# Two placements moved in a two-block transformer kernel: one chunk's transposes within a group of feed-forward products, and the loads of the second block's parameters

## The edit

Two things move. In the first pair of each feed-forward (p is 0) TensorE's `turn` of chunk 6 goes from behind M3 to behind M5, ahead of M6; ScalarE's `turned` goes ahead of its high part of M7, and VectorE's ahead of its low part of M7. And `load_params2`, 28 small DMAs, goes from GpSimd's queue (where it stood behind the last mixer of the first block) to SyncE's queue, into the last feed-forward of the first block, behind the last tile of chunk 2.

```diff
--- before.py
+++ after.py
@@ -504,9 +504,13 @@
                         for key, blocks in (("w_branch", (2, 3, 0, 1, 4, 5, 6, 7)), ("w_out", range(KB))):
                             for c in blocks:
                                 load_tile(sp, t, a[key][lay][c * P:(c + 1) * P, :])
+
+                    def between(last=lay == LAYERS - 1 and half == 1):
+                        if last:
+                            load_params2(sp)
                     load_ffn(sp, t, first["ffn"], f"f{half}", lay, kmajor(a["ffn_w_gate"][lay, half]),
                              kmajor(a["ffn_w_up"][lay, half]), a["ffn_w_down"][lay, half],
-                             (first["mix"], lay) if half == 1 else None, before, lambda: None)
+                             (first["mix"], lay) if half == 1 else None, before, between)
                     before = (first["ffn"], f"f{half}", lay, 1)
                 assert t.k == T1
             for lay in range(LAYERS):
@@ -905,12 +909,12 @@
                 if p == 0:
                     pe.wait_ge(ff[2].sem, ff[2].at(f"{tag}.sl1"))
                 product("M5", sum_part(1, 1), True)
+                if p == 0:
+                    turn(PLAIN - 1)
                 pe.wait_ge(ff[1].sem, ff[1].at(f"{tag}.m1s.{p}"))
                 product("M6", sum_part(0, 0))
                 pe.wait_ge(ff[1].sem, ff[1].at(f"{tag}.m5s.{p}"))
                 product("M3", sum_part(1, 0))
-                if p == 0:
-                    turn(PLAIN - 1)
                 pe.wait_ge(ff[1].sem, ff[1].at(f"{tag}.u2s.{p}"))
                 product("M7", sum_part(0, 1))
                 product("M2", x_part(4, 0), True)
@@ -1636,11 +1640,11 @@
                 kept(m1s, "M1", "m1s", p)
                 hi(p, "M3")
                 kept(m5s, "M5", "m5s", p)
+                if p == 0:
+                    turned(c - 1)
                 hi(p, "M7")
                 kept(u2s, "M6", "u2s", p)
                 hi(p, "M2")
-                if p == 0:
-                    turned(c - 1)
                 hi(p, "M4")
                 t.k += PAIR_SLOTS
                 e.wait_ge(ff[2].sem, ff[2].at(f"{tag}.c12.{p}"))
@@ -3013,7 +3017,6 @@
                 t.k = FFN_TILES
                 low(e, t, T1 - 2 * FFN_TILES + 2, nc.gpsimd)
             e.wait_ge(first["mix"][2].sem, first["mix"][2].at("mc3"))
-            load_params2(e)
             ok(p_.memset(tmask[:], 0.0))
             fill(tmask[:], [[1, P]], 0, -1, ALU.is_ge, NEG)
             ok(p_.memset(levels[:], 0.0))
```

## The program it belongs to

```python
D_MODEL = 1024; SEQ = 256; DEPTH = 2; D_FF = 2816

def swiglu(h, w_gate, w_up, w_down):
    return (jax.nn.silu(h @ w_gate) * (h @ w_up)) @ w_down

def first_block(x, ...):
    for layer in range(DEPTH):
        x = x + 0.5 * swiglu(rmsnorm(x, norm_g[layer, 0]), ffn_w_gate[layer, 0], ffn_w_up[layer, 0], ffn_w_down[layer, 0])
        x = x + hybrid_mixer(rmsnorm(x, norm_g[layer, 1]), ...)
        x = x + 0.5 * swiglu(rmsnorm(x, norm_g[layer, 2]), ffn_w_gate[layer, 1], ffn_w_up[layer, 1], ffn_w_down[layer, 1])
    return x

def second_block(x, ...):
    for i in range(DEPTH):
        f = swiglu_ffn(rmsnorm_2(x, ffn1_norm_pre[i]), ffn1_w_in[i], ffn1_w_out[i])
        x = x + 0.5 * rmsnorm_2(f, ffn1_norm_post[i])
...
```

## Where the time went without the edit

| | before |
|---|---|
| time, median of 3 | 2618.01 us (2617.86 to 2618.59) |
| profiled execution: time, span | 2618.59 us, 2616.8 us |
| PE busy | 2584.4 us (99%) |
| PEld busy | 2239.9 us (86%) |
| DVE busy | 1801.2 us (69%) |
| ACT busy | 1554.9 us (59%) |
| POOL busy | 849.9 us (32%) |
| chain that ended last | PE 88%; ACT 4%; SPq 3%; DVE 2%; DMA 2% |
| DMA | 447.20 MB, mean 171 GB/s |

### One profiled run, no edit

How to read it: one execution, slowest core, us unless ns; L and a number is a source line. 1 busy time by engine, 2 the same in 40 slices (tenths; PEclk the granted TensorE clock), 3 DMA queues, 4 the chain that set the end, 5 groups by cost and what they waited for, 6 DMA issues and landing times.

```text
span 2616.8 us, 42862 instructions
## 1 busy us (share of the span) xinstructions
PE 2584.4 (99%) x16554; PEld 2239.9 (86%) x16554; DVE 1801.2 (69%) x2641; ACT 1554.9 (59%) x2202; POOL 849.9 (32%) x443
## 2 busy tenths in 40 slices
PE   9999999999999999999999999999999999999999
PEld 7888998888888998888889999988878899999787
DVE  6873645876863745876876787368768767873686
ACT  5655665656565655656565745665655657456655
POOL 0007672000017675000008754810100187548100
PEclk9999999999999999999999999999999999999999
DMA  9546548547545548548548732585485387425752
GB/s 287 178 132 178 145 152 252 172 152 242 182 131 176 145 161 252 181 136 251 180 111 191 172 83 82 175 252 180 134 257 178 98 202 161 86 78 186 241 185 97
DMA packets 349931, 447.20 MB, mean 171 GB/s; under 512 B 30398, under 2 KB 239296, under 8 KB 349728
## 3 DMA queue, kind: packets, MB, share of 16 engines
q1 hardware_dynamic: 347984, 442.80, 56.8%
q10 hardware_dynamic: 816, 1.21, 0.1%
q0 software_dynamic: 928, 0.45, 0.1%
HBM read 443.31 MB, written 1.05 MB: 170 GB/s over the span
## 4 chain that ended last, share of the span: by engine, by line
PE 88%; ACT 4%; SPq 3%; DVE 2%; DMA 2%; issue 1%; DVEq 0%; ACTq 0%
PE PS L610 27%; PE PS L612 26%; PE PS L611 26%; SPq L403 1%; PE PS L863 1%; ACT wp L634 1%; DMA ring<-in_ffn_w_up_dram 1%; PE PS L1284 1%; DMA ring<-in_ffn_w_in_dram 1%; PE PS L1357 1%; DVE wp L642 1%; ACT xh L1494 1%; SPq L431 1%; PE PS L1347 1%; PE PS L1087 1%
## 5 line engine op out<-in xcount | busy, mean ns | idle before, releaser
L642 POOL TENSOR_TENSOR wp<-ring,wp 128x1024 fp32r<-128x1024 f32 (+2 forms) x332 | 786.0, 2385 | 1480.1 <-ACT wp L634 1479.7
L634 ACT ACTIVATE wp<-ring 128x1024 fp32r<-128x1024 f32 x712 | 746.7, 1054 | 558.5 <-PE PS L610 370.0
L642 DVE TENSOR_TENSOR wp<-ring,wp 128x1024 fp32r<-128x1024 f32 x380 | 459.4, 1221 | 198.5 <-ACT wp L634 198.1
L610 PE MATMUL PS<-wp,xh 128*128 128x512 f32 (+2 forms) x1440 | 567.2, 394 | 3.9 <-DVE wp L642 2.3
L612 PE MATMUL PS<-wp,xl 128*128 128x512 f32 (+2 forms) x1440 | 557.7, 387 | 0.0
L611 PE MATMUL PS<-wp,xh 128*128 128x512 f32 (+2 forms) x1312 | 506.9, 386 | 0.0
L610 PE MATMUL PS<-xh,wp 128*128 128x256 f32 x1536 | 444.8, 290 | 0.1
L612 PE MATMUL PS<-xh,wp 128*128 128x256 f32 x1536 | 434.4, 283 | 0.0
L611 PE MATMUL PS<-xl,wp 128*128 128x256 f32 x1536 | 434.3, 283 | 0.0
L610 PE MATMUL PS<-wp,hh 128*128 128x512 f32 x832 | 329.1, 396 | 5.9 <-ACT W L1623 5.9
L610 PEld LDWEIGHTS PS<-wp,xh 128*128 128x128 f32 x1440 | 270.5, 188 | 68.3 <-issue 8.9
(11 more groups left out here) (354 smaller groups left out, 3526.3 us busy)
## 6 DMA issues: line engine op xcount, KB each, us to landing
ring<-in_mix_w_in_dram SPq DMA_DIRECT2D x256, 256.0 KB, 3.8
ring<-in_ffn_w_in_dram SPq DMA_DIRECT2D x224, 256.0 KB, 3.6
ring<-in_ffn_w_down_dram SPq DMA_DIRECT2D x176, 256.0 KB, 3.6
ring<-in_w_in_dram SPq DMA_DIRECT2D x176, 256.0 KB, 3.0
ring<-in_ffn_w_out_dram SPq DMA_DIRECT2D x176, 256.0 KB, 3.8
W<-in_ffn_w_in_dram SPq DMA_DIRECT2D x64, 512.0 KB, 7.0
ring<-in_ffn_w_gate_dram SPq DMA_DIRECT2D x112, 256.0 KB, 3.2
ring<-in_ffn_w_up_dram SPq DMA_DIRECT2D x112, 256.0 KB, 4.0
```

Source lines behind the costliest of these rows:

```text
L610: first_ = mm(o, w[0], x[0], start=start, stop=False, skip_group_check=True)
L634: act_(dst, src, ACT.Copy).then_inc(hi_ready, 1)
L642: (engine or v_).tensor_tensor(dst, src, part_views(t, wh)[0], ALU.subtract).then_inc(lo[t.slot()], 1)
```

## On the chip

The kernel now needs 0.60% more time.

| | before | after |
|---|---|---|
| time, median | 2617.94 us (2616.59 to 2618.59, 4 runs) | 2633.42 us (2632.61 to 2635.04, 4 runs) |
| ratio, 95% interval | | 1.0060 (1.0043 to 1.0078) |
| span of the profiled execution | 2616.8 us | 2631.2 us |
| PE busy | 2584.4 us | 2583.8 us |

What follows compares the result with a forecast made beforehand. TensorE is busy in 99% of the span, so what counts is whether the moved work delays it. 2618.0 + 3.6 (transposes) + 5 (parameter loads) = 2626.6 us, between 2621.0 and 2631.0.

Steps and rivals of the forecast that it cites:

- lands some 4 us later: First weight tile of chunk 3, issued at 1029 behind the loads, lands some 4 us later; TensorE gets it at 1035.
- the prediction's own 10 us, 4 us and 5 us: Chunk 3's first tile: 10 us issuing 28 loads on SyncE, landing some 4 us after issue, 5 us lost once.
- the parameter term: 28 parameter loads on SyncE's queue ahead of chunk 3's first tile: TensorE gets it late, 5 us lost, once.
- The transposes: Ahead of M6 they wait for VectorE's gated product of chunk 6: +0.45 us a time, 8 times, +3.6 us.
- 1.2 less 0.4 less 0.3 us: M6 starts 1.2 us later; given back: 0.4 us transposes behind M3, some 0.3 us pause and restart around M3, M7.
- The rival that was named: Without GpSimd's issues tiles ahead of chunk 3 land earlier, 1.5 us pauses go, SyncE's stall hidden: 2620; within 0.2% had 0.19.

## Afterwards

### Why the prediction was wrong

**The outcome.** The change costs 15.5 us (ratio 1.0060, 1.0043 to 1.0078) where 8.6 us were forecast, 2633.4 us where at most 2631.0 were allowed. The direction was right, the size was not. The main cause is that the parameter loads, put on SyncE's queue in front of the weight tiles of chunk 3, lie in a backlog on few DMA engines, so that the next tile lands late and TensorE stands still for 11.3 us. With these loads moved alone the kernel took 2632.15 us against 2618.44 us, 13.7 us over before, with a wait of 12.8 us at that tile.

**The step that failed: "lands some 4 us later".** The prediction priced the 28 loads by their issuing alone: 10 us of SyncE, then a tile that lands 4 us after its issue, as if nothing lay in front of it, 5 us lost. The issuing was near right: 8.8 us in the changed kernel. But the tile landed 11.7 us after its issue. Meanwhile the DMA engines together were busy with the tiles behind it (a DMA share of 1.09 at 1028), and then only about one of 16 was (0.08 at 1032). The runs separate the two causes, issuing and backlog:

| parameter loads on SyncE's queue | SyncE held | longest wait of ScalarE for the tile | over before |
|---|---|---|---|
| all 28, 441 KB | 9.1 us | 15.0 us | 13.7 us |
| the 4 largest, 344 KB | 2.1 us | 10.5 us | 8.8 us |
| the 24 small, 97 KB | 7.5 us | 3.9 us | 0.5 us (not to be told from 0) |
| all, split so that they spread | 10.6 us | 7.2 us | 5.2 us |

Four loads that hold SyncE for 2 us cost 8.8 us; twenty-four that hold it for 7.5 us cost next to nothing. With the same bytes split, so that each load divides by 16 (or is of 15 or 12 rows), 10.6 us of issuing remain, the tile lands 4.4 us after its issue, and the loss is 5.2 us. These are the prediction's own 10 us, 4 us and 5 us: they hold for loads that leave no backlog. So bytes on few engines bring the greater part, and the issuing adds to it. In the changed kernel the DMA share while the loads are issued is 0.07 at 29 GB/s, about one engine of 16; all 441 KB at that rate would be 15 us (an estimate, were one engine to carry them all), and ScalarE's wait for the tile ended 20.6 us after the first of the loads was issued (1017.28 to 1037.90).

The Trainium skill has the rule behind it, in "DMA: Bandwidth & Descriptors", section "Why a DMA increments its semaphore by 16 and not by 1": a DMA is spread over the largest number of engines, up to 16, that divides the slowest dimension of both its sides, and a queue of SyncE or ScalarE takes the lowest-numbered ones. By that rule a load of 31 rows goes to one engine, the lowest, 12 rows to 12 engines, and 16 rows to all; of a contiguous single row the Trainium skill says in the same section that software can split it, so that it is spread. The trace agrees as far as it shows engines: the share of 0.07 while the loads are issued, and a tile that lands 4.4 us after its issue once single rows were cut in 16 and the 31 rows were loaded as 16 and 15. Which engine it was, no run here shows.

**What the sum left out: the clock.** After several microseconds of standing still TensorE's granted clock went from 1.00 to 0.50, from 2.4 to 1.2 GHz, and was still there at 1042, behind the restart at 1040.27. The two tiles behind the wait took 7.31 us in place of 5.45 us: another 1.9 us. So the parameter term is 11.3 + 1.9 us, less about 1.1 us of small waits around it that the kernel before had (1.19 and 0.30 us) and the changed one not (0.41 us): 12.1 us by the trace of the changed kernel. With the loads moved alone the same working gives 12.83 + 1.81 - 1.49 = 13.15 us, against 13.7 us by the times. TensorE's waits for GpSimd's low parts grew too, from 1.0 us to 1.7 us in the changed kernel and 2.5 us with the loads alone; why stays open.

**The transposes: the right mechanism, a term too large.** Foreseen was that the transposes, put ahead of M6, wait for VectorE's gated product of chunk 6, which comes only behind the low parts of M6. So it is: the wait at this place is 1.48 us in place of 0.74 us, and M6 starts at 99.33 us in place of 98.22, where 99.4 was forecast. But more is given back behind it than was counted. By the starts of the second pair, against those of the first, each feed-forward of the kernel with the transposes moved alone loses 0.20 to 0.31 us, 1.9 us in all 8, not 0.45 us a time (the prediction's own terms, 1.2 less 0.4 less 0.3 us, give 0.5). Some 0.9 us of the 1.11 us lost ahead of M6 come back: 0.36 us are the transposes at their old place behind M3, the pauses ahead of M3 (0.18 us) and of M4 (0.15 us shorter) are absorbed by the later arrival, and some 0.2 us are slow restarts that fall away. By the times this kernel took 2619.63 us against 2618.95 us (ratio 1.0002, 0.9993 to 1.0011), so 3.6 us are ruled out, and whether it loses 2 us or nothing stays open. This error and that of the loads have opposite signs and partly cancel: the total was forecast 6.8 us too low, the loads' term alone 8.7 us (5 us against 13.7).

**The rival that was named.** The strongest way to no slowdown was that GpSimd's issues had crowded the DMA ahead of chunk 3 and that SyncE's stall would be hidden. A part of it may show: the pause ahead of the transposes of chunk 1 fell from 1.19 to 0.41 us in the changed kernel, and with the loads moved alone there was none. That is a microsecond, against 13.7 lost.

### What to carry to other kernels

A queue's cost for a later transfer has two parts: the time in which it issues what stands in front, and the backlog which that leaves on the DMA engines. The second is counted in bytes per engine, not in bytes: the same 441 KB cost 13.7 us as loads of 1, 2, 12 and 31 rows, and 5.2 us once they were cut so that they spread. A DMA share near 1/16 in the table by stretch is its sign. Load such rows where nothing urgent follows on the same queue, or cut them so that their first dimension divides by 16; and when an engine that is 99% busy is left waiting for several microseconds, add what its lower clock costs afterwards.

### What the runs showed of the hardware that was not expected

- SyncE issued a row load in 0.25 us, 0.29 us from one to the next; GpSimd took 0.48 us for the same, and ScalarE's small loads had taken about 0.32 us.
- With 2.1 us of large row loads in front, SyncE's own issuing of the next tiles was held up: single issues took up to 3.13 us, where 0.37 to 0.47 us are usual.
- The same 344 KB on GpSimd's queue with the 24 small loads on SyncE's cost nothing that could be measured (ratio 1.0006, 0.9996 to 1.0015). Before the change a load of 124 KB on GpSimd's queue landed 5.4 us after its issue. That run differs from the others in the queue of the large loads and in when they are issued, so which of the two spares the tiles isn't shown.
